# Two decoder blocks with a mixture of experts: expert weights laid out with neighbouring rows on one partition, and tokens turned with every eighth feature to a chunk

### Which function is being tuned?

```python
def grouped_moe(x, router_w, router_bias, w_gate, w_up, w_down):
    ...
    def expert_block(args):
        xb, ei = args
        hb = jax.nn.silu(xb @ w_gate[ei]) * (xb @ w_up[ei])
        return hb @ w_down[ei]

    yb = lax.map(expert_block, (buf.reshape(NB, MOE_BLOCK, D), blk_e)).reshape(R, D)
    dest = jnp.zeros((A,), jnp.int32).at[order].set(dest_sorted)
    y = (yb[dest].reshape(T, TOP_K, D) * gate[..., None].astype(x.dtype)).sum(1)
    return y.reshape(B, S, D)
```

### What does the change do?

Each expert's weight rows are dealt to the partitions in another order. Before, row 128k + p lay on partition p as its k-th chunk, so one partition read pieces of 2 KB (gate and up) or 4 KB (down), far apart in memory. After, partition p holds rows 8p to 8p + 7 of the gate and up weights, 16 KB in a row, and rows 2p and 2p + 1 of the down weights, 8 KB in a row. Chunk k of the features is then every eighth feature from k on, so the turns of the token tiles read their input at a step of eight elements (32 bytes). For the same reason chunk k of the hidden features has to be the even or the odd ones: the weight blocks of the gate and up matmuls take every second column. The number of instructions, their shapes and the buffers stay.

```diff
--- before.py
+++ after.py
@@ -377,7 +377,9 @@
             act.activation(cosT[:, :, 0:16], tiled(kk, 8), ACT.Sin)
             act.activation(cosT[:, :, 16:32], tiled(kk, 8), ACT.Sin).then_inc(sin_done.sem, 1)
 
-        def turn_tile(src, n, b4=4, b5=5, ready=None):
+        def turn_tile(src, n, b4=4, b5=5, ready=None, chunks="p (k f) -> p k f"):
+
+            src = src.rearrange(chunks, k=8)
 
             for half in range(2):
                 view = bank(b4 if half == 0 else b5)
@@ -385,7 +387,7 @@
                     P.wait_ge(*ready[half])
                 for j in range(4):
                     k = 4 * half + j
-                    m = tr(view[:, 128 * j:128 * j + 128], src[:, 128 * k:128 * k + 128])
+                    m = tr(view[:, 128 * j:128 * j + 128], src[:, k])
                 m.then_inc(n.sem, 1)
 
         def rope(dst, src, tmp, t, heads):
@@ -3236,11 +3238,11 @@
         def one_expert(w, e):
 
             if ORDER[e] < MORE:
-                return w[0][ORDER[e]].rearrange("(k p) c -> p k c", p=128)
+                return w[0][ORDER[e]].rearrange("(p k) c -> p k c", p=128)
             if which[0] is None:
                 Y.wait_ge(flag_done, 1)
                 which[0] = sync.value_load(FLG[0:1, 1:2], min_val=0, max_val=15)
-            return w[0][bass.ds(which[0], 1)].rearrange("a (k p) c -> p (a k) c", p=128)
+            return w[0][bass.ds(which[0], 1)].rearrange("a (p k) c -> p (a k) c", p=128)
 
         def load_expert(e):
 
@@ -3776,7 +3778,7 @@
             if j != 1:
                 P.wait_ge(xt_a, j)
                 P.wait_ge(xt_v, j)
-            turn_tile(XG[j % 4], xg_turned, turned_bank(j), turned_bank(j) + 1)
+            turn_tile(XG[j % 4], xg_turned, turned_bank(j), turned_bank(j) + 1, chunks="p (f k) -> p k f")
 
         def turned_bank(j):
             return 2 if j == 1 else 4
@@ -3810,6 +3812,9 @@
         def rows_of(x):
             return 128 if QUAD[x] is None else NS
 
+        def halves(w):
+            return w.rearrange("p (g c k) -> p g k c", g=2, k=2)
+
         def pe_moe():
             meet(P, out4_over)
             P.wait_ge(r_exp, 2)
@@ -3827,7 +3832,7 @@
                     for m_ in range(4):
                         gb = bank(up_bank(x) + m_ // 2)[:, NS * (m_ % 2):NS * (m_ % 2) + w]
                         for k in range(NK):
-                            m = mm(gb, wgu[x][:, k, 128 * m_:128 * m_ + 128], XT[x % 6][:, k, 0:w], k == 0, k == 7)
+                            m = mm(gb, halves(wgu[x][:, k, :])[:, m_ // 2, m_ % 2], XT[x % 6][:, k, 0:w], k == 0, k == 7)
                         if m_ == 1:
                             m.then_inc(gu_half.sem, 1)
                     m.then_inc(gu_done.sem, 1)
@@ -3902,7 +3907,7 @@
                     V.wait_ge(gs_done, 1)
                 for q in range(4):
                     m = vec.transpose(XT[y % 6][32 * q:32 * q + 32, :, lo:lo + 32],
-                                      xg[32 * a:32 * a + 32, :].rearrange("p (k q c) -> p k q c", q=4, c=32)[:, :, q, :])
+                                      xg[32 * a:32 * a + 32, :].rearrange("p (q c k) -> p k q c", q=4, c=32)[:, :, q, :])
             m.then_inc(xt_v.sem, 1)
 
         def dve_moe():
```

### What did one profiled run look like?

One profiled execution on the slowest core, in us unless ns is written; L12 is line 12 of the kernel. 1 busy time (PEld: TensorE's weight loads), 2 busy tenths in 40 slices (PEclk: granted clock), 3 DMA queues, 4 the chain that ended last, 5 costly groups with the idle time before them and its releaser, 6 DMA issues.

```text
span 2344.6 us, 25543 instructions
## 1 busy us (share of the span) xinstructions
PE 2250.1 (96%) x9297; PEld 1287.0 (55%) x9297; DVE 1438.3 (61%) x2951; ACT 583.6 (25%) x1339; POOL 730.2 (31%) x565
## 2 busy tenths in 40 slices
PE   8899999999999999999999999999999999969995
PEld 4677656764444444444444566774465464448784
DVE  4544424556667888877868546667541144678877
ACT  2344433331223223323231211112110031100105
POOL 1000000016555565565456000001752105522225
PEclk9999999999999999999999999999999999979998
DMA  7000210032011011011025410110343022378986
GB/s 243 1 1 1 90 37 1 1 110 81 36 36 36 19 36 36 19 36 36 18 91 171 113 36 14 45 36 33 138 156 140 0 72 75 126 266 265 309 256 267
DMA packets 134972, 204.34 MB, mean 87 GB/s; under 512 B 17480, under 2 KB 75720, under 8 KB 134840
## 3 DMA queue, kind: packets, MB, share of 16 engines
q1 hardware_dynamic: 127208, 183.61, 23.2%
q0 software_dynamic: 6768, 18.80, 3.1%
q10 hardware_dynamic: 864, 0.22, 0.0%
HBM read 172.26 MB, written 36.19 MB: 89 GB/s over the span
## 4 chain that ended last, share of the span: by engine, by line
PE 68%; DVE 13%; POOL 8%; issue 7%; ACT 2%; DMA 2%; SPq 0%; POOLq 0%; DVEq 0%; ACTq 0%
PE banks L172 64%; PE banks L175 4%; POOL arena L2209 3%; DVE arena L3904 2%; DVE arena L2106 2%; DVE arena L2058 1%; DMA arena<-x_scratch 1%; DVE arena L2074 1%; POOL arena L1488 1%; DVE arena L2114 1%; POOL arena L1489 0%; POOL arena L1483 0%; POOL arena L1506 0%; POOL arena L1491 0%; DVE arena L931 0%
## 5 line engine op out<-in xcount | busy, mean ns | idle before, releaser
L172 PE MATMUL banks<-arena 128*128 128x512 f32 (+13 forms) x8203 | 2148.1, 451 | 55.4 <-DVE arena L483 10.7
L172 PEld LDWEIGHTS banks<-arena 128*128 128x128 f32 (+4 forms) x8203 | 1175.3, 182 | 966.9 <-issue 861.6
L260 POOL TENSOR_TENSOR arena<-arena 128x1 f32<-128x1 f32 (+1 forms) x93 | 78.8, 847 | 447.3 <-DVE arena L2745 311.8
L2209 POOL TENSOR_TENSOR arena<-arena 128x512 f32<-128x512 f32 (+3 forms) x160 | 167.2, 1047 | 130.9 <-issue 76.1
L1483 POOL TENSOR_TENSOR arena<-arena 128x512 f32<-128x512 f32 x4 | 9.3, 2323 | 572.5 <-PE banks L175 453.4
L175 PE MATMUL banks<-arena 128*128 128x128 f32 (+1 forms) x1000 | 146.3, 278 | 19.3 <-DMA arena<-x_scratch,slots 6.5
L175 PEld LDWEIGHTS banks<-arena 128*128 128x128 f32 (+1 forms) x1000 | 114.8, 141 | 58.5 <-issue 45.8
L2074 DVE TENSOR_TENSOR arena<-arena 128x512 f32<-128x512 f32 (+3 forms) x160 | 128.3, 863 | 23.6 <-ACT arena L1995 23.6
L3904 DVE STREAM_TRANSPOSE arena<-arena 32x256 f32<-32x256 f32 x304 | 132.4, 436 | 4.0
L2106 DVE TENSOR_TENSOR arena<-arena,banks 128x512 f32<-128x512 f32 (+4 forms) x160 | 89.6, 624 | 24.0 <-ACT banks L2013 24.0
L2195 POOL PARTITION_ALL_REDUCE arena<-arena x32 | 59.6, 1903 | 98.6 <-issue 89.0
(11 more groups left out here) (351 smaller groups left out, 1836.3 us busy)
## 6 DMA issues: line engine op xcount, KB each, us to landing
arena<-in_w_gate_up_dram SPq DMA_DIRECT2D x17, 2048.0 KB, 11.3
x_scratch<-arena SPq DMA_DIRECT2D x40, 512.0 KB, 2.9
arena<-in_w_down_dram SPq DMA_DIRECT2D x17, 1024.0 KB, 12.7
arena<-in_o_w_in_dram SPq DMA_DIRECT2D x32, 512.0 KB, 5.4
arena<-x_scratch SPq DMA_DIRECT2D x32, 512.0 KB, 6.0
arena<-in_x_dram SPq DMA_DIRECT2D x16, 512.0 KB, 7.2
arena<-in_w_in_dram SPq DMA_DIRECT2D x16, 512.0 KB, 7.2
arena<-in_w_xkv_dram SPq DMA_DIRECT2D x4, 2048.0 KB, 10.4
```

The costliest lines, as they stand in the source:

```text
L172: return pe.matmul(o, a, b, start=start, stop=stop)
L260: return pool.tensor_tensor(y, v, mhalf[:, 0:v.shape[1]], ALU.pow)
L2209: m = pool.tensor_tensor(su, sx(g, h, 0, 0)[:, 0, :] if g and c == 1 else su, s, ADD)
```

### What were the times without the change?

| | |
|---|---|
| median of 3 runs | 2350.29 us (2346.78 to 2351.58) |
| the profiled execution: time, span | 2345.9 us, 2344.6 us |
| granted TensorE clock, mean | 0.99 |
| TensorE, VectorE, ScalarE, GpSimd busy over the span | 96%, 61%, 25%, 31% |
| 2150 to 2200 us, among the experts: TensorE, weight loads, VectorE busy, of 50 us | 50.00, 39.43, 36.35 us |
| the same 50 us: share of the DMA engines, rate | 0.95, 301 GB/s |
| gate and up weights, 2048 KB: median from issue to landing | 11.3 us |
| down weights, 1024 KB: median from issue to landing | 12.7 us |
| longest wait for a DMA in the chain that ended last (rows read back, from 2290.18 us) | 20.87 us |

### Did it help?

The edit cost 1.4% of the run time.

The changed kernel takes 2383.05 us (median of 4 runs, 2379.86 to 2384.22) against 2350.76 us (median of 4 runs, one more than in the table of the kernel before): a ratio of 1.0139 with a 95% interval of 1.0121 to 1.0156, 32 us slower. The forecast went the right way, but 2364 us was 19 us too low: it forecast 13 us of loss.

A forecast was written before the change was run, and what follows sets the result against it. TensorE was taken to set the pace, 12.1 us an expert. Experts turning two tiles added 12 us, tiles turned on TensorE 2, longer runs gave back 2: 12 us slower, 2364 us, range 2339 to 2398.

The forecast's parts named there:

- a strided transpose would take 0.18 us more: VectorE transposes reading every eighth element: 0.18 us more each, 0.62 us in all, estimated at 0.7 ns an element.
- the longer transposes of a plain expert hide in VectorE's idle time: Experts turning one tile: sixteen transposes take 2.9 us more, just under VectorE's idle 3.37 us, so no loss.
- a double tile exceeds it by only 2.4 us: Three experts turning two tiles: 32 transposes take 5.7 us more and outrun VectorE's slack by about 2.4 us.
- some 4 us for each, 12 us in all: Loss charged for the three experts turning two tiles, as the experts behind them have almost no slack to catch up.
- the first turns cost nothing: Start of VectorE's turns: no charge of their own; sixteen longer transposes were taken to hide in plain experts.
- the forecast's slow rival: VectorE transposes at half rate: about 0.27 us more each, 81 us over 304, against some 35 us slack: 2395 us; no separate chance.
- the central case: Whole kernel: transposes 0.18 us longer, 12 us net loss, 2364 us; slower given 0.46.
- the longer runs relieve DMA engines nobody waits for: Weight loads: DMA engines busy 0.95 of the time but not waited for; only the last part can gain, 0 to 4 us.
- The 2 us given back for them: Last part, reloading rows behind the final weights: longer runs in memory credited with 2 us in the sum.
- the 2 us charged for the two tiles turned on TensorE: First two tiles, turned on TensorE from strided weights: about 2 us added.
- the even and odd columns might slow the weight loads past a matmul: Gate and up matmuls: weight loads slowed past 299 ns would be as bad as 2395 us; no separate chance.

### Why was the prediction right in direction and wrong in size?

**The main cause.** The loss is the strided read of the VectorE transposes and, within 3 us, nothing else. With only those reads put back to neighbours, the changed kernel took 2349.26 us, 0.9997 of the time before (0.9987 to 1.0007); with only those reads strided, the old kernel took 2382.06 us, 1.0141 of it (1.0124 to 1.0158), as the whole change did (1.0139). A transpose went from 436 to 634 ns.

**That a strided transpose would take 0.18 us more** was nearly right: 0.198 us was measured. The price came from two short comparisons of 96 elements in the routing, one of which wrote at a step of three elements and took 70 ns more. It is another instruction, and the stride is on the other side, so the agreement is partly luck.

**That the longer transposes of a plain expert hide in VectorE's idle time, and that a double tile exceeds it by only 2.4 us,** was the step that failed. The forecast saw VectorE wait 3.37 us for TensorE in an expert, saw that sixteen transposes would take 2.9 us more (3.2 us measured), and took every expert with one tile as free. It then set the same 3.37 us against the 5.7 us of a double tile and charged some 4 us for each, 12 us in all, with the experts behind it. The starts of the turns in the two timelines of VectorE show where the delay arose:

| stretch, by the start of its first turn | before, us | after, us | delay grows by, us |
|---|---|---|---|
| three plain tiles | 2098.37 | 2098.01 | 5.8 |
| a double tile, two plain ones behind it | 2127.49 | 2132.90 | 8.8 |
| two plain tiles | 2167.64 | 2181.88 | 0.0 |
| a double tile, one plain one behind it | 2191.89 | 2206.13 | 7.9 |
| two plain tiles | 2220.25 | 2242.42 | 0.0 |
| a double tile, two plain ones behind it | 2244.51 | 2266.67 | 12.7 |
| end of the last of these tiles | 2276.50 | 2311.34 | |

So of the twelve plain tiles only six were free. The first two cost 3.2 and 2.8 us, and four of the five behind a double tile 1.7 to 3.2 us each. Before, VectorE's waits for others over these 15 items added up to 26.1 us: about 3 us in front of six items, 5.9 us in front of one, 0.5 us in front of one near the start, and none in front of the other seven, which are the first two and the five behind a double tile. And the 3.37 us was used twice: it stands ahead of a double tile, where it hides the longer plain tile before it. Behind a double tile there was no wait, as these lines of the kernel before show for the second and for the third one, up to the end:

```profile
2207.49 0.49 DVE L3924 SCALAR_TENSOR_TENSOR arena<-arena,banks 128x320 f32<-128x320 f32 x1
2207.89 7.18 DVE L3904 STREAM_TRANSPOSE arena<-arena 32x256 f32<-32x256 f32 x16
...
2244.51 14.38 DVE L3904 STREAM_TRANSPOSE arena<-arena 32x256 f32<-32x256 f32 x32
2258.92 0.75 DVE L3937 TENSOR_SCALAR arena<-banks,arena 128x512 f32<-128x512 f32 x1
...
2260.51 7.17 DVE L3904 STREAM_TRANSPOSE arena<-arena 32x256 f32<-32x256 f32 x16
...
2269.29 7.17 DVE L3904 STREAM_TRANSPOSE arena<-arena 32x256 f32<-32x256 f32 x16
2276.50 1.41 DVE L3937 TENSOR_SCALAR arena<-banks,arena 128x512 f32<-128x512 f32 x2
```

Each double tile therefore cost its full 6.2 to 6.3 us, not 2.4 us.

A sum over all places would have come close. The 18 tiles have 288 transposes; at the 0.198 us measured they are 57.0 us of new work against 26.1 us of waits, a loss of at least 30.9 us. In fact the waits fell to 4.2 us and so took in 21.9 us; the difference is 35.1 us. The stretch grew from 178.1 us (2098.37 to 2276.50) to 213.3 us (2098.01 to 2311.34), by 35.2 us, and the profiled span by 34.0 us. In both kernels the chain that ended last leaves VectorE at that end, for the adding of the rows to memory.

Two kernels with the same six strided tiles' worth of work, 19 us, showed that the place decides: with the tiles in front of idle time the ratio was 1.0001; with them where no idle time followed, two of the double tiles among them, it was 1.0088.

**That the first turns cost nothing** failed too: the first sixteen transposes stand ahead of a small sum for which TensorE waits, and its stop there went from 0.50 to 3.64 us.

**That a read at half rate would give 2395 us,** the forecast's slow rival, had a price per transpose, 0.27 us, that was a third too high against the 0.198 us measured. But it used a total of slack, 35 us, where the central case used a slack per expert. Summed in that way with the central case's own 0.18 us and the 26 us of waits that the trace before shows, the loss is 0.18 x 288 - 26 = 26 us, nearer to the 32 us measured than the 13 us forecast.

**That the longer runs relieve DMA engines nobody waits for** was right. The gate and up weights of an expert landed after 10.1 instead of 11.3 us at the median, and with the strided reads taken out the kernel gained nothing (0.9997). The 2 us given back for them in the sum, and the 2 us charged for the two tiles turned on TensorE, do not show, though only their sum was measured: the 16 transposes of those two tiles on TensorE took 418 ns at the median against 421 ns before.

**That the even and odd columns might slow the weight loads past a matmul** did not happen. With neighbour reads on VectorE but every second column in the weight blocks, the 1,024 gate and up matmuls took 302 ns on average and waited 1.4 us in all. The 308 ns of the changed kernel are not the columns' doing: with the old weights and strided transposes the mean was 309 ns.

### What carries over to other kernels?

An engine that is idle for part of each round isn't idle in all of them: lay the new work against its idle time place by place, from the timeline, and look at the start, behind each double portion and at the end, where this kernel had none. Count each idle stretch once, for the work ahead of it. When a layout moves a stride from the DMA to an engine, ask whether the DMA was waited for at all, and what that engine pays. Here reads at a step of two elements, 8 bytes, cost nothing (2349.66 us against 2349.18 us, one run each); a whole layout with that step was not tried.

### What did the runs show of the hardware?

A transpose of 32 x 256 float32 on VectorE took 436 ns with its input elements 4 or 8 bytes apart, 629 ns with 16 bytes and 632 to 634 ns with 32 bytes. The Trainium skill, SBUF — State Buffer, section Door 1: The DMA port swizzle, says that SBUF has lines of 16 bytes, that a line has to be hit at least twice for full rate, and that "4 fp32" can therefore be strided for free. The first part fits the runs: at a step of two a line gives two elements, at four only one. The figure does not fit, if it means a step of four: that cost the full 0.19 us. The measurement decides; a transpose at a step of three was not tried. Only the comparison in the routing had that step, on its output side, and took 70 ns more for 96 elements, 0.7 ns each; that hints at the cost beginning at 12 bytes and shows it for no transpose.

On TensorE, a weight block that reads every second column, 8 bytes apart, was not slower to any extent that reached the matmuls: 302 ns with it and transposes of neighbours, 302 ns too in the kernel with the old weights and step-two transposes. The weight loads took 199 ns on average in the first and 193 ns in the second.

A stop of TensorE was followed by a lower granted clock. Stretches of the changed kernel around its stop of 6.91 us (columns: stretch, us, busy of TensorE, weight loads, VectorE, ScalarE, GpSimd, granted clock, DMA share, GB/s):

```profile
2140.00:2147.00 7.00, 6.78 (x33) 4.52 (x31) 6.83 (x12) 0.18 (x1) 1.06 (x1) 1.00 0.76 195
2147.00:2154.00 7.00, 0.30 (x1) 0.34 (x2) 6.83 (x12) 0.51 (x1) 0.00 (x0) 0.66 0.58 243
2154.00:2161.00 7.00, 7.00 (x33) 7.00 (x33) 6.84 (x13) 0.00 (x0) 2.62 (x2) 0.61 0.54 87
2161.00:2168.00 7.00, 7.00 (x40) 5.57 (x40) 6.84 (x12) 0.44 (x1) 1.39 (x2) 1.00 0.16 32
```

The mean over 2154 to 2161 us is 0.61, a mixture of the two levels of 2.4 and 1.2 GHz, and between 2156 and 2163 us single matmuls took up to 475 ns, where all 46 between 2175 and 2181 us, at a granted clock of 1.00, took 299 or 300 ns. Such stretches are the likely reason why the mean matmul rose from 299 to 308 ns, 7 us of busy time over the 1,024. They come behind the stops, and they can explain only a small part of the loss: VectorE's work and waits make up the whole stretch, and its waits, the only place where a slow TensorE could hold it up, come to 4.2 us in all.
